# Eight norms summed by one matmul each, and the modulation units of attention spread 4, 6, 4, 10

## The edit

Eight of the 28 norms, those in `FOLDED`, are summed in another way. ScalarE writes their Squares in float32, two channel tiles at a time, to one accumulator and one further buffer; VectorE adds the second, third and fourth pair into the accumulator and then its two halves into one bf16 tile; one matmul with ones sums over the partitions. In the plan their sum, inverse and scaling stand 7 us later. In attention the 24 modulation units stand 4, 6, 4 and 10 in the lists of the head groups, and the four rates are 278, 298, 288 and 261 in place of 290, 310, 300 and 225.

```diff
--- before.py
+++ after.py
@@ -130,9 +130,16 @@
 LO_PARTS = (range(0, 6), range(6, KR))
 
 
+FOLDED = {(0, 0, 2), (0, 0, 3), (0, 1, 1), (0, 2, 2), (0, 2, 3), (1, 0, 1), (1, 0, 3), (2, 0, 1)}
+
+
 def norm_pieces(l, sub, t, sq, total, inv, scale, step):
 
     pieces = [("ACT", at, ("sq", l, sub, t, part)) for part, at in enumerate(sq)]
+    if (l, sub, t) in FOLDED:
+        total, inv, scale = total + 7, inv + 7, scale + 7
+        pieces += [("DVE", at, ("fold", l, sub, t, part)) for part, at in enumerate(sq) if part > 0]
+        pieces += [("DVE", sq[-1], ("fold", l, sub, t, 4))]
     pieces += [("PE", total, ("sum", l, sub, t)), ("ACT", inv, ("inv", l, sub, t))]
     if scale is not None:
         pieces += scaled_pieces(l, sub, t, scale, step)
@@ -250,7 +257,7 @@
             e, place, piece = timed.pop(0)
             at[e, s].append(piece)
             if e == "PE":
-                clock += MM * {"sum": 8, "xb": 8, "gate": 8, "ri": 4, "lo": 6 - 2 * (piece[2] == 1)}[piece[0]]
+                clock += MM * {"sum": 1 if piece[1:] in FOLDED else 8, "xb": 8, "gate": 8, "ri": 4, "lo": 6 - 2 * (piece[2] == 1)}[piece[0]]
         for e, place, piece in placed:
             if place == (s,):
                 at[e, s].append(piece)
@@ -316,12 +323,14 @@
             wo(0, NT - 1, 2 * (FIRST[2, 0, 0] + 1), 2 * LAST[2, 0, NT - 1] - 2)
         for t in range(NT):
             qk(hg, 1, t)
-            if t % 2 == 0:
+            if hg == 3:
+                mod(2)
+            elif t == 0:
                 mod(1)
         if hg < 3:
             for t in range(NT):
                 v(hg + 1, t)
-                if t % 2 == 0:
+                if t == 2:
                     mod(1)
             for t in range(NT):
                 qk(hg + 1, 0, t)
@@ -336,7 +345,7 @@
     return jobs
 
 
-RATE = (290, 310, 300, 225)
+RATE = (278, 298, 288, 261)
 
 
 def side_plan(jobs):
@@ -513,7 +522,7 @@
 
 SIGS = ("consts_in", "cbf_in", "x_in0", "x_in1", "x_in2", "x_in3", "w_in0", "w_in1", "w_in2", "w_in3", "w_in4", "w_in5", "w_in6", "w_in7", "w_in8", "w_inxb", "w_ingate", "wri_in",
         "out0", "out1", "cact_set",
-        "mod_mm", "mod_add", "mod_fin", "sq_set", "norm_mm", "log_set", "inv_set", "ntmp_set", "h_set",
+        "mod_mm", "mod_add", "mod_fin", "sq_set", "fold_set", "norm_mm", "log_set", "inv_set", "ntmp_set", "h_set",
         "gate_up_mm", "up_mm", "silu_set", "act_set", "down_mm", "x_set",
         "side_mm", "qkv_set", "z_mm", "e_set", "odd_set", "sp_set",
         "r_mm", "E_set", "w_set", "o_mm", "o_set", "wo_mm",
@@ -555,6 +564,8 @@
 
     gelu = sb("gelu", [128, 2, TH], F32)
     sq = gelu[:, :, :].bitcast(BF16).rearrange("p a (b c) -> p (a b) c", c=512)
+    folded, folding = gelu[:, 0, :], gelu[:, 1, :]
+    fold_out = gelu[:, 1, 0:256].bitcast(BF16)
     gg = [gelu[:, c, :] for c in range(2)]
 
     nrm = sb("nrm", [128, 4, 512], F32)
@@ -647,6 +658,11 @@
             ins.then_inc(sig["mod_mm"].sem, sig["mod_mm"].mark((l, u)))
 
         def norm_sum(out, l, sub, t):
+            if (l, sub, t) in FOLDED:
+                q.wait_ge(sig["fold_set"], (l, sub, t, 4))
+                ins = mm(out, ones_bf, fold_out, True, True)
+                ins.then_inc(sig["norm_mm"].sem, sig["norm_mm"].mark((l, sub, t)))
+                return
             for k in range(KD):
                 q.wait_ge(sig["sq_set"], (l, sub, t, k // 2))
                 ins = mm(out, ones_bf, sq_of(l, sub, t)[:, k, :], k == 0, k == KD - 1)
@@ -897,6 +913,12 @@
             if 0 < i < len(NORMS) - 1:
                 q.wait_ge(sig["norm_mm"], NORMS[i - 1])
             two = slice(2 * part, 2 * part + 2)
+            if (l, sub, t) in FOLDED:
+                if part >= 2:
+                    q.wait_ge(sig["fold_set"], (l, sub, t, part - 1))
+                out = (folding if part else folded).rearrange("p (a c) -> p a c", c=512)
+                act(out, xT[:, t, two, :], AF.Square, "sq_set", (l, sub, t, part))
+                return
             act(sq_of(l, sub, t)[:, two, :], xT[:, t, two, :], AF.Square, "sq_set", (l, sub, t, part))
 
         def shifted(l, sub, t, k):
@@ -1129,6 +1151,16 @@
         def resid(l, sub, b, o, t, key):
             done(h.scalar_tensor_tensor(out=xT[:, t, o, :], in0=banks[b][:], scalar=gsc[l][:, sub * KD + o:sub * KD + o + 1],
                                         in1=xT[:, t, o, :], op0=ALU.mult, op1=ALU.add), "x_set", key)
+
+        def fold(l, sub, t, part):
+            if part < 4:
+                q.wait_ge(sig["sq_set"], (l, sub, t, part))
+                if part > 1:
+                    q.wait_ge(sig["fold_set"], (l, sub, t, part - 1))
+                done(h.tensor_tensor(out=folded, in0=folded, in1=folding, op=ALU.add), "fold_set", (l, sub, t, part))
+            else:
+                q.wait_ge(sig["fold_set"], (l, sub, t, 3))
+                done(h.tensor_tensor(out=fold_out, in0=folded[:, 0:512], in1=folded[:, 512:1024], op=ALU.add), "fold_set", (l, sub, t, 4))
 
         def conv(hh, n, part):
             if part == 0:
@@ -1203,6 +1235,8 @@
                     mod_scale(*args)
                 elif kind == "mod_gate":
                     mod_gate(*args)
+                elif kind == "fold":
+                    fold(*args)
                 elif kind == "conv":
                     conv(*args)
                 elif kind == "ix":
```

## What the kernel has to compute

```python
D_MODEL, BATCH, SEQ, DEPTH, SB_HEADS = 1024, 8, 2048, 2, 16
D_FF = ((8 * D_MODEL // 3 + 127) // 128) * 128
def rmsnorm(x, g):
    xf = x.astype(jnp.float32)
    inv = lax.rsqrt(jnp.mean(xf * xf, axis=-1, keepdims=True) + EPS)
    return (xf * inv).astype(x.dtype) * g

def sublayer_input(x, g, mod_j):
    shift, scale, gate = mod_j[:, 0], mod_j[:, 1], mod_j[:, 2]
    h = rmsnorm(x, g) * (1 + scale[:, None, :]) + shift[:, None, :]
    return h, (1 + gate)[:, None, :]

def swiglu(h, w_gu, w_down):
    g, u = jnp.split(h @ w_gu, 2, axis=-1)
    return (jax.nn.silu(g) * u) @ w_down
...
    for layer in range(DEPTH):
        mod = (c_act @ mod_w[layer] + mod_b[layer]).reshape(B, N_SUB, 3, D_MODEL)
        h, g = sublayer_input(x, norm_g[layer, 0], mod[:, 0])
        x = x + MACARON_W * g * swiglu(h, ffn_w_gu[layer, 0], ffn_w_down[layer, 0])
        h, g = sublayer_input(x, norm_g[layer, 1], mod[:, 1])
        ...   # layer 0: stick-breaking attention, layer 1: RG-LRU block, giving y
        x = x + g * y
        h, g = sublayer_input(x, norm_g[layer, 2], mod[:, 2])
        x = x + MACARON_W * g * swiglu(h, ffn_w_gu[layer, 1], ffn_w_down[layer, 1])
    return rmsnorm(x, final_norm_g)
```

## Where the time went without the edit

| what | value |
|---|---|
| median of 3 runs | 3031.25 us (3028.73 to 3449.66) |
| the profiled execution's own time | 3031.75 us |
| span of the slowest core in it | 3030.2 us (cores 3018.7 to 3030.2) |
| TensorE busy | 2870.2 us, 95% of the span |
| VectorE busy | 1562.0 us, 52% |
| ScalarE busy | 1510.6 us, 50% |
| chain that ended last | TensorE 83%, ScalarE 7%, issue 4%, VectorE 3%, DMA 2% |
| granted TensorE clock, slowest core | 0.988 |

### Profiler output for the unedited kernel

How to read it: one execution, slowest core, us unless ns; L and a number is a source line. 1 busy time by engine, 2 the same in 40 slices (tenths; PEclk the granted TensorE clock), 3 DMA queues, 4 the chain that set the end, 5 groups by cost and what they waited for, 6 DMA issues and landing times.

```text
span 3030.2 us, 41839 instructions; the slowest of 8 cores (3018.7 to 3030.2 us)
## 1 busy us (share of the span) xinstructions
PE 2870.2 (95%) x14768; PEld 1261.3 (42%) x14768; DVE 1562.0 (52%) x1807; ACT 1510.6 (50%) x1827; POOL 113.8 (4%) x219
## 2 busy tenths in 40 slices
PE   3999999899999998889999999999999999999998
PEld 1444444344443432334444444444444444444443
DVE  1323323688889887854233233234655645555324
ACT  3231311699999999954132122126565566545112
POOL 0000000000000000000000000000000000000000
PEclk9999999999999999989999999999999999999999
DMA  9663543033331332023434343533335333244433
GB/s 186 126 126 71 103 84 57 15 63 53 60 71 22 57 63 43 15 42 70 79 71 78 72 77 70 106 71 70 62 56 91 63 70 66 49 75 96 105 72 89
DMA packets 33320, 220.81 MB, mean 73 GB/s; under 512 B 3680, under 2 KB 3808, under 8 KB 11360
## 3 DMA queue, kind: packets, MB, share of 16 engines
q0 software_dynamic: 30960, 201.21, 37.2%
q1 hardware_dynamic: 2160, 16.93, 1.6%
HBM read 410.93 MB, written 8.39 MB: 138 GB/s over the span
## 4 chain that ended last, share of the span: by engine, by line
PE 83%; ACT 7%; issue 4%; DVE 3%; DMA 2%; DVEq 0%; ACTq 0%; POOL 0%; SPq 0%; POOLq 0%
PE bank L627 83%; ACT nrm L888 2%; DMA early<-mod_w 1%; DVE nrm L1125 1%; ACT e_sb L888 1%; ACT hT L888 1%; ACT L888 1%; ACT gelu L888 1%; DVE xT L1130 1%; DMA xT<-x 1%; ACT sp_sb L888 0%; ACT sg L888 0%; DVE onT L1116 0%; ACT ra L888 0%; ACT bank L888 0%
## 5 line engine op out<-in xcount | busy, mean ns | idle before, releaser
L627 PE MATMUL bank<-hT,wslot 128*128 128x512 bf16 x6144 | 1372.1, 381 | 22.8 <-ACT sg L888 17.3
L627 PEld LDWEIGHTS bank<-hT,wslot 128*128 128x128 bf16 x6144 | 594.6, 98 | 759.8 <-issue 71.6
L888 ACT ACTIVATE sg<-bank 128x512 f32<-128x512 f32 x352 | 208.7, 595 | 963.7 <-PE bank L627 963.1
L1228 DVE TENSOR_TENSOR actT<-bank,sg 128x512 bf16<-128x512 f32 x352 | 242.2, 690 | 849.7 <-PE bank L627 645.9
L627 PE MATMUL bank<-actT,wslot 128*128 128x512 bf16 x2816 | 621.1, 380 | 1.2 <-DVE xT L1130 1.1
L1130 DVE SCALAR_TENSOR_TENSOR xT<-bank,gsc,xT 128x512 f32<-128x512 f32 x512 | 378.6, 748 | 309.5 <-PE bank L627 306.2
L627 PEld LDWEIGHTS bank<-actT,wslot 128*128 128x128 bf16 x2816 | 275.3, 98 | 336.7 <-issue 8.9
L888 ACT ACT_TABLE_LOAD x126 | 161.7, 1283 | 155.6 <-PE bank L627 135.6
L1279 DVE TENSOR_TENSOR e_sb<-e_sb,nrm 128x2048 bf16<-128x2048 f32 x87 | 199.4, 2292 | 57.8 <-ACT nrm L888 57.1
L888 ACT ACTIVATE e_sb<-bank 128x1024 f32<-128x1024 f32 x194 | 198.3, 1022 | 18.1 <-PE bank L627 16.2
L888 ACT ACTIVATE hT<-nrm,sm 128x512 bf16<-128x512 f32 x192 | 132.1, 720 | 73.1 <-DVE nrm L1125 73.1
(11 more groups left out here) (86 smaller groups left out, 1898.5 us busy)
## 6 DMA issues: line engine op xcount, KB each, us to landing
wslot<-ffn_w_gu POOLq DMA_DIRECT2D x88, 1024.0 KB, 7.9
wslot<-ffn_w_down POOLq DMA_DIRECT2D x32, 1024.0 KB, 7.8
wslot<-mod_w POOLq DMA_DIRECT2D x24, 1024.0 KB, 7.9
early<-mod_w POOLq DMA_DIRECT2D x12, 1024.0 KB, 17.1
wslot<-ffn_w_down POOLq DMA_DIRECT2D x16, 768.0 KB, 6.3
xT<-x SPq DMA_DIRECT2D x4, 2048.0 KB, 16.3
out<-onT SPq DMA_DIRECT2D x6, 1024.0 KB, 4.4
wxb<-lru_w_in POOLq DMA_DIRECT2D x10, 512.0 KB, 5.7
```

The costliest lines, as they stand in the source:

```text
L627: return h.matmul(out, lhsT=lhsT, rhs=rhs, start=first, stop=final, skip_group_check=skip)
L888: h.activation(out=out, in_=in_, func=func, **kw).then_inc(sig[name].sem, sig[name].mark(key))
L1228: done(h.tensor_tensor(out=actT[:, 2 * pu + cc, cols(t)], in0=banks[2 + n % 2][:], in1=sgs[n % 2][:], op=ALU.mult), "act_set", (*run, n))
```

## Forecast, written ahead of the run

The prediction took TensorE, busy for 95% of the span, to bound the kernel. From 3031.25 us it took 12.1 us for the norms and 1.5 us for attention, giving 3017.6 us; it predicted 3017.5 us, range 3010 to 3026.

## Measured

Change in run time: -0.52%.

The changed kernel takes 3013.69 us (median of 6 runs, 3012.28 to 3016.2) against 3030.61 us for the kernel before on the same chip: the ratio is 0.9948, 95% interval [0.9934, 0.9963], so it is 11 to 20 us shorter, 16 in the middle. Two of the six runs of the kernel before, of 3427.81 and 3449.66 us, were slow ones, with a lower granted clock on one die's cores, and the ratio leaves them out. The profiled execution took 3015.69 us, its slowest core 3014.1 us.

A forecast was written before the change was run, and what follows sets the result against it.

The forecast's parts named there:

- TensorE's time for 56 matmuls: Feed-forward norms: each of eight gives up seven matmuls of 0.216 us, 1.51 us a norm, together 12.1 us saved.
- that the additions cost nothing: Feed-forward norms: VectorE's additions, about 4.3 us a norm or 34 us in all, were counted as adding nothing.
- its strongest opponent: Norms: additions delay products and SiLU, 1.5 us each; added units lengthen last head group; about 3037 us, no separate chance.
- a net 1.5 us from attention: Attention: moving modulation units saves 3 to 4 us in three head groups, less 2 us charged in the last.
- That the last group would take the units into its holes: Last head group: TensorE idles 9.6 us of one 40 us stretch, so most of 6 us added fits there.
- the charge: Last head group: 2 us counted as lost for the six modulation units added there.
- The price of a unit: Attention: one modulation unit costs TensorE about 1.0 us, as read beside feed-forward.
- the reason given for the middle groups: Earlier head groups: TensorE and ScalarE both close to full, so removing 2 us of TensorE work gives 1 to 1.5 us.

## Review

### Why the prediction was right, and where its terms were off

The prediction said 3017.5 us, in a range of 3010 to 3026; 3013.69 us was measured, inside the range and 3.8 us under the point. The forecast gain was 13.6 us, the measured one 16.

**The main cause** is TensorE's time for 56 matmuls. TensorE is the bound in feed-forward, and each of eight norms there gave up seven matmuls of 0.216 us, 12.1 us by count. With the one matmul of each norm issued eight times, and nothing else altered, 10.9 us of it came back in the feed-forward stretches. The norms alone, with attention as before, gave a ratio of 0.9967, 10 us. This step was right.

**Wrong: that the additions cost nothing, since their queue is some 30% busy and the sum comes later.** The additions themselves were priced well: 1.22 us for 1024 columns and 0.69 us for 512, 4.4 us a norm, and outside of one run of feed-forward no stretch shows a cost. But putting the scaling of a norm 7 us later moved the scaling of one norm, (0, 2, 2) by layer, sublayer and block of tokens, into the Squares and additions of norm (0, 2, 3), which the plan places 30 us behind it. This fell on the last up tiles (products with w_gu) of a group, which the down tiles (products with w_down) need at once. Both queues run in order, so a SiLU and the product behind it came late, and TensorE waited 3.1 us there (and once before for 0.3 us) where it had waited 1.1 us. In the profiled execution 1.7 us of clock went too; with the norms alone six of eight cores had the same waits and lost none. The sum had this run 3.0 us shorter, and it got 1.2 us longer, so 4.2 us were lost. With norm (0, 2, 3) alone placed 7 us later, the run went from 234.4 to 229.1 us and the kernel to 3007.18 us. At the start of three other runs the scaling of one norm stands among the additions of the next too, and TensorE waits 1.3 us there where it waited 1.6 us; so the meeting alone does not cost; it cost at the end of a group of up tiles. Whether the additions alone would do it at that place was not tested. The average load of VectorE said nothing of this. The prediction had named this mechanism as its strongest opponent, at 1.5 us a norm; it came in one place. The row to read was the end of a group of up tiles, and what the plan puts in front of its last product.

**Mis-sized: a net 1.5 us from attention.** The units alone gave a ratio of 0.9982, 5 us; the stretches of attention add up to 3.9 us. The prediction took 3 to 4 us from three groups by the work removed, and charged 2 us in the last. The first group gave nothing (175.5 to 175.9 us), the second and third 2.6 and 2.7 us, and the last, with six units more, got no longer (180.7 to 180.3 us). That the last group would take the units into its holes was right, and the charge too high. The price of a unit was read too high as well: its 32 matmuls hold TensorE for 0.8 us from their first start to the next matmul's, not for 1.0.

**Wrong: the reason given for the middle groups,** that TensorE and ScalarE are both near full, and that the gain is about half of the TensorE work removed. With every unit's matmuls issued twice, 6 units cost the second group 2.6 us and 4 units the third 1.9 us, so the price of about half is fair for the work. But the second group lost 1.5 units and the third 2.5, which gives 0.7 and 1.2 us at that price, if it holds in both directions, and 2.6 and 2.7 us were measured. The rest goes with how the jobs are spread. A step of attention is a chain that goes between TensorE and ScalarE twice, and each half-step has a place for side jobs. The change brought the half-steps with two jobs (that together come to 7 or 8 matmuls of 512 columns) from seven to four in the second group and from five to none in the third. With the work of the third group unchanged, and eight half-steps given two jobs and the next none, the group took 185.9 us for 182.7 us, 0.4 us for each. So three and five fewer are worth some 1.2 and 2.0 us, an estimate from that average. Of the sixteen blocks of 512 queries in these groups, the eight with fewer such half-steps shrank by 0.06 to 1.32 us, and the seven with as many as before changed by 0.18 us or less. With the eight half-steps given two jobs, ScalarE's idle time in the third group rose from 10.2 to 14.3 us, which I read as the second job delaying ScalarE's next input, and the empty half-step not bringing it back. The first group had two such half-steps before and one after, and gained nothing.

The errors had opposite signs: 4.2 us lost where nothing was counted, 2.4 us more than counted from attention, and 3.4 us more from the other norms. That the total came within 4 us of the point is in part luck. The six norms outside the run with the collision shortened their stretches by 12.5 us, 2.1 us each where 1.51 was counted. With the eight matmuls put back these stretches stayed 0.2 to 1.0 us shorter than in the kernel before. In two of them, the second run of the second feed-forward and the first of layer 1, the clock was full before and after, so there it is not clock but the placing of the pieces: TensorE's waits fell from 1.6 to 1.3 us. In the others the cores of one kernel differ by more than this remainder.

On the price of the additions: the Trainium skill's page "VectorE: DVE Perf Modes", in its section on the TRN2 errata, gives (N + 151) / 0.96 ns for a float32 addition of two tensors, an estimate of 1224 ns for 1024 columns and 691 ns for 512. The trace agrees, with medians of 1224 and 692 ns.

### What to carry to other kernels

Where TensorE is the bound and another engine has time, sums before a reduction by ones are worth moving: here 1.5 us a norm for 4.4 us of VectorE. After shifting a piece in a static plan, look at what now stands next to it in each in-order queue, not at the engine's average load; one collision took 4 of the 12 us that the eight norms were to give. In a loop whose steps go between two engines that are both nearly full, spread side jobs one to a gap: two in one gap and none in the next cost 0.4 us on average here.

### What the runs showed of the hardware that was not expected

A wait of 3.1 us on TensorE had the same busy time around it (6.88 of 10 us) in two cores of one execution, and the granted clock of these 10 us was 1.00 in one and 0.83 in the other. Both cores ran the kernel with the norms changed and attention as before. The same stretch, the first run of the second feed-forward, took 231.1 us on some cores and 234.4 to 234.9 us on others, in kernels with the same instructions there. Besides the 1.7 us at the wait, as much or more is lost or not where the run begins behind attention: with the norms alone, the third product came 6.3 us after the first on two cores and 3.9 us on six. So a single core's stretch behind a wait was uncertain by 2 to 4 us here, whatever the change. The Trainium skill's page "TensorE: Matmul & The Clock Gate", in the part on the HAM clock gate, says that the gate has two states, half and full rate, set by how busy the engine has been recently, and that the number of matmuls run at the low one at a kernel's start differs between runs of the same kernel. The clock of 0.83 over 10 us, a mixture of the two, agrees with the first; the two outcomes here stood in the middle of a kernel, on cores of one execution.
